# Loads around the first group's mixers in another order, and w_in in two halves by columns

### Which function is being tuned?

```python
h = rms_norm(x, g_mix)
u = h @ w_in + b_in                      # 1024 -> 1792: conv value | gate | q | k | v
y_conv = silu(layer_norm(depthwise_conv31(a * sigmoid(gate))))      # 512 channels
y_attn = windowed_gqa_with_sink(rope(q), rope(k), v, attn_sink)     # 8 heads, window 128
x = x + concat(y_conv, y_attn) @ w_out + b_out
x = x + memory_cross_attention(rms_norm(x), rms_norm(mem), ...)     # 256 memory rows, 4 heads
x = x + (silu(h2 @ w_gate) * (h2 @ w_up)) @ w_down                  # h2 = rms_norm(x), d_ff 2816
out = rms_norm(x, g_final)
```

### What was edited?

w_in is loaded and cast in two halves by columns: 0 to 768 (q, k, v; all 8 row blocks), then 768 to 1792 (conv value and gate); x of tile 1 is loaded between the halves. The q, k, v projections of tiles 0 and 1 both come before the first conv projection. A list `gate` holds the first output projection (group 0, tile 0) as an operation to wait for. The loads of group 1 (q, k, v, s_y, x) and the first four ring loads wait for it; group 1's s_y loads have a slack of 40 us. The SBUF places of the two sets of x tiles are swapped (set 0 was at 105 KB, over the second conv output buffer at 88 to 109 KB; set 1 was at 56). The cast that was issued just before each output projection and each memory score product is issued just after it.

```diff
-    wstage = [reg(7 * k if k < 6 else 170 + 7 * (k - 6), 7, F32, 1792) for k in range(KC)]
+    WCOL = ((0, 768), (768, 1792))
+    wstage = [[reg((7 * k if k < 6 else 170 + 7 * (k - 6)) + 3 * h, 3 + h, F32, WCOL[h][1] - WCOL[h][0]) for h in range(2)] for k in range(KC)]
+    w_in_b = [[Buf(w_in[k][1].atoms[0:3]) for k in range(KC)], [Buf(w_in[k][1].atoms[3:7]) for k in range(KC)]]
...
+    def load_win(k, h):
+        c0, c1 = WCOL[h]
+        dma("sp", wstage[k][h][0], w_in_d[:, k, c0:c1], [], [wstage[k][h][1]], (win_sem, win_sem2)[h][k], [wop])
...
-    for k in range(4):
-        load_win(k)
+    for k in range(KC):
+        load_win(k, 0)
     load_x(1)
-    for k in range(4, KC):
-        load_win(k)
+    for k in range(KC):
+        load_win(k, 1)
...
-    for k in range(4):
-        conv_win(k)
+    for k in range(KC):
+        conv_win(k, 0)
     build_t(0, bank_all)
-    for k in range(4, 6):
-        conv_win(k)
+    for k in range(KC):
+        conv_win(k, 1)
     build_t(1, bank_all)
-    for k in range(6, KC):
-        conv_win(k)
...
-        bq, bqb = a_proj(n, 0, 512)
-        bkv, bkvb = a_proj(n, 512, 256)
-        a_rope(n, bq, bqb, bkv, bkvb)
-        if n > 0:
-            a_qk(n - 1)
+        for n_ in {0: (0, 1), 1: ()}.get(n, (n,)):
+            bq, bqb = a_proj(n_, 0, 512)
+            bkv, bkvb = a_proj(n_, 512, 256)
+            a_rope(n_, bq, bqb, bkv, bkvb)
+            if n_ > 0:
+                a_qk(n_ - 1)
...
-    xres = [[mk((105, 56)[s_] + 4 * t, 4, F32, D) for t in range(4)] for s_ in range(2)]
+    xres = [[mk((56, 105)[s_] + 4 * t, 4, F32, D) for t in range(4)] for s_ in range(2)]
...
-            dma("sp", qT..., s_q[g], [q_g[g]], [qT_b], qT_sem, (), 0.0 if g else 30.0)
+            dma("sp", qT..., s_q[g], [q_g[g]], [qT_b], qT_sem, gate if g == 1 else (), 0.0 if g else 30.0)
...
-        yl_last[0] = dma("sp", ybuf(g, t)[0], s_y[...], ..., yt_sem[...])
+        yl_last[0] = dma("sp", ybuf(g, t)[0], s_y[...], ..., yt_sem[...], gate if g == 1 else (), 40.0 if g == 1 else 0.0)
...
-                dma("sp", xs[t][0], x_d[b * P:(b + 1) * P, :], [], [xs[t][1]], xres_sem[g % 2][t])
+                dma("sp", xs[t][0], x_d[b * P:(b + 1) * P, :], [], [xs[t][1]], xres_sem[g % 2][t], gate if g == 1 else ())
...
             def a():
+                st["b"] = proj(t, WO, ...)
+                if g == 0 and t == 0:
+                    gate.append(sc.ops[-1])
                 pace(g)
-                st["b"] = proj(t, WO, ...)
...
             def s_mm():
+                st["s"] = proj(t, WK, ...)
                 pace(g)
-                st["s"] = proj(t, WK, ...)
...
     for j in range(NSLOT):
-        ring_load(j, [wo_op, yl_last[0]])
+        ring_load(j, gate)
```

More of the change, by code:

```diff
@@ L442, in build_program, with conv_win @@
     win_sem = [DmaSem(nc, "win%d" % k) for k in range(KC)]
-    wstage = [reg(7 * k if k < 6 else 170 + 7 * (k - 6), 7, F32, 1792) for k in range(KC)]
[L445 to L451, removed]
+    WCOL = ((0, 768), (768, 1792))
+    wstage = [[reg((7 * k if k < 6 else 170 + 7 * (k - 6)) + 3 * h, 3 + h, F32, WCOL[h][1] - WCOL[h][0]) for h in range(2)] for k in range(KC)]
+    w_in_b = [[Buf(w_in[k][1].atoms[0:3]) for k in range(KC)], [Buf(w_in[k][1].atoms[3:7]) for k in range(KC)]]
+    win_sem2 = [DmaSem(nc, "wing%d" % k) for k in range(KC)]
+    def load_win(k, h):
+        c0, c1 = WCOL[h]
+        dma("sp", wstage[k][h][0], w_in_d[:, k, c0:c1], [], [wstage[k][h][1]], (win_sem, win_sem2)[h][k], [wop])
+    def conv_win(k, h):
+        sa, sb2 = wstage[k][h]
+        wa = w_in[k][0]
+        wb = w_in_b[h][k]
+        lo = WCOL[h][0]
+        for c0, c1, e in ((0, 288, "dve"), (288, 544, "act"), (544, 768, "pool")) if h == 0 else ((768, 1152, "dve"), (1152, 1472, "act"), (1472, 1792, "pool")):
             part = Buf([Atom()])
@@ L454, in conv_win @@
             if e == "dve":
-                o = sc.op("dve", lambda c0=c0, c1=c1: nc.vector.tensor_copy(wa[:, c0:c1], sa[:, c0:c1]), reads=[sb2], writes=[part], cost=0.55)
+                o = sc.op("dve", lambda c0=c0, c1=c1: nc.vector.tensor_copy(wa[:, c0:c1], sa[:, c0 - lo:c1 - lo]), reads=[sb2], writes=[part], cost=0.3 + 0.08 * h)
             elif e == "act":
-                o = sc.op("act", lambda c0=c0, c1=c1: nc.scalar.copy(wa[:, c0:c1], sa[:, c0:c1]), reads=[sb2], writes=[part], cost=0.7)
+                o = sc.op("act", lambda c0=c0, c1=c1: nc.scalar.copy(wa[:, c0:c1], sa[:, c0 - lo:c1 - lo]), reads=[sb2], writes=[part], cost=0.4 + 0.06 * h)
             else:
-                o = sc.op("pool", lambda c0=c0, c1=c1: nc.gpsimd.tensor_copy(wa[:, c0:c1], sa[:, c0:c1]), reads=[sb2], writes=[part], cost=1.3)
+                o = sc.op("pool", lambda c0=c0, c1=c1: nc.gpsimd.tensor_copy(wa[:, c0:c1], sa[:, c0 - lo:c1 - lo]), reads=[sb2], writes=[part], cost=0.5 + 0.22 * h)
             for a in wb.atoms:
@@ L614, in a_proj @@
         pairs = [(ones_pad[:], bpad[:, c0:c0 + w])] + [(ha[:, kc, :], w_in[kc][0][:, c0:c0 + w]) for kc in range(KC)]
-        o = sc.op("pe", mm_group(bk[:, 0:w], pairs), reads=[cb2, bpad_b, hb] + [w_[1] for w_ in w_in], writes=[bkb], cost=pe_cost(9, w))
+        o = sc.op("pe", mm_group(bk[:, 0:w], pairs), reads=[cb2, bpad_b, hb] + w_in_b[0 if c0 < 768 else 1], writes=[bkb], cost=pe_cost(9, w))
         a_last[0] = o
@@ L965, in f @@
         def f():
-            dma("sp", qT.rearrange("p a n -> p (a n)"), s_q[g], [q_g[g]], [qT_b], qT_sem, (), 0.0 if g else 30.0)
+            dma("sp", qT.rearrange("p a n -> p (a n)"), s_q[g], [q_g[g]], [qT_b], qT_sem, gate if g == 1 else (), 0.0 if g else 30.0)
             gs = sorted(set(b_ // 4 for b_ in range(b0, b1)))
-            dma("sp", kz[:, :, (b0 - lo) * P:(b1 - lo) * P], s_k[:, :, b0 * P:b1 * P], [k_g[k] for k in gs], [kz_b], kz_sem, (), 0.0 if g else 30.0)
-            dma("sp", vz[:, b0 - lo:b1 - lo, :], s_vv[:, b0:b1, :], [vv_g[k] for k in gs], [vz_b], vz_sem, (), 0.0 if g else 30.0)
+            dma("sp", kz[:, :, (b0 - lo) * P:(b1 - lo) * P], s_k[:, :, b0 * P:b1 * P], [k_g[k] for k in gs], [kz_b], kz_sem, gate if g == 1 else (), 0.0 if g else 30.0)
+            dma("sp", vz[:, b0 - lo:b1 - lo, :], s_vv[:, b0:b1, :], [vv_g[k] for k in gs], [vz_b], vz_sem, gate if g == 1 else (), 0.0 if g else 30.0)
             for t in range(2 if g else 4):
@@ L976, in build_program @@
     yl_last = [None]
+    gate = []
     def pace(g):
@@ L983, in y_load @@
         b = 4 * g + t
-        yl_last[0] = dma("sp", ybuf(g, t)[0], s_y[b * P:(b + 1) * P, :], y_b0 + (y_b1 if g else []), [ybuf(g, t)[1]], yt_sem[t % 2 + (2 if g == 0 and t > 1 else 0)])
+        yl_last[0] = dma("sp", ybuf(g, t)[0], s_y[b * P:(b + 1) * P, :], y_b0 + (y_b1 if g else []), [ybuf(g, t)[1]], yt_sem[t % 2 + (2 if g == 0 and t > 1 else 0)], gate if g == 1 else (), 40.0 if g == 1 else 0.0)
     def banks_free(n):
@@ L1218, in a @@
             def a():
+                st["b"] = proj(t, WO, [WO_b], lambda k: ymixT[:, k, t * P:(t + 1) * P], ymc_b + [yma_b[t]], True)
+                if g == 0 and t == 0:
+                    gate.append(sc.ops[-1])
                 pace(g)
-                st["b"] = proj(t, WO, [WO_b], lambda k: ymixT[:, k, t * P:(t + 1) * P], ymc_b + [yma_b[t]], True)
             def b():
@@ L1274, in s_mm @@
             def s_mm():
+                st["s"] = proj(t, WK, WK_b, lambda k: ha[:, k, :], [hb], False)
                 pace(g)
-                st["s"] = proj(t, WK, WK_b, lambda k: ha[:, k, :], [hb], False)
             def s_max():
```

### Where does the old version spend its time?

One profiled execution on the slowest core, in us unless ns is written; L12 is line 12 of the kernel. 1 busy time (PEld: TensorE's weight loads), 2 busy tenths in 40 slices (PEclk: granted clock), 3 DMA queues, 4 the chain that ended last, 5 costly groups with the idle time before them and its releaser, 6 DMA issues.

```text
span 2008.0 us, 34383 instructions; the slowest of 8 cores (1985.2 to 2008.0 us)
## 1 busy us (share of the span) xinstructions
PE 1846.9 (92%) x11516; PEld 974.5 (49%) x11516; DVE 1109.5 (55%) x2430; ACT 873.2 (43%) x1761; POOL 120.6 (6%) x206
## 2 busy tenths in 40 slices
PE   4989998863389999999999999999999999999997
PEld 2545557741135444544454455445444544544443
DVE  5657666553257546643854485467447644754442
ACT  4535534531155444544545354544445453545210
POOL 2100100000100000000000000000001000000000
PEclk7999998766699999999999999999999999999999
DMA  8898865789763316322622363163326223431542
GB/s 263 209 198 217 176 165 168 148 180 194 124 94 127 124 38 235 114 92 79 231 96 93 124 208 116 46 217 119 103 79 219 97 90 132 168 103 56 188 142 100
DMA packets 80934, 284.71 MB, mean 142 GB/s; under 512 B 7159, under 2 KB 38777, under 8 KB 62872
## 3 DMA queue, kind: packets, MB, share of 16 engines
q1 hardware_dynamic: 73592, 237.74, 37.0%
q0 software_dynamic: 2560, 27.99, 10.6%
q10 hardware_dynamic: 4608, 16.78, 2.0%
HBM read 273.16 MB, written 65.10 MB: 168 GB/s over the span
## 4 chain that ended last, share of the span: by engine, by line
PE 78%; DMA 7%; DVE 5%; issue 5%; SPq 3%; ACT 2%; DVEq 0%; ACTq 0%; POOL 0%; POOLq 0%
PE bank L369 52%; PE bank L1447 15%; PE bank L377 5%; DMA arena<-s_y 3%; SPq L359 3%; PE bank L778 2%; PE bank L1086 2%; DMA s_v<-arena 1%; DMA arena<-w_in 1%; PE bank L512 1%; ACT arena L390 1%; PE bank L1090 1%; DVE arena L1368 1%; DVE arena L1056 1%; DVE arena L1211 0%
## 5 line engine op out<-in xcount | busy, mean ns | idle before, releaser
L369 PE MATMUL bank<-arena 128*128 128x512 bf16 (+1 forms) x5724 | 1274.7, 375 | 13.3 <-DVE stat L394 6.6
L369 PEld LDWEIGHTS bank<-arena 128*128 128x128 bf16 x5724 | 555.1, 98 | 616.0 <-issue 38.8
L1447 PE MATMUL bank<-arena 128*128 128x512 bf16 x1408 | 323.2, 379 | 0.6 <-DVE arena L1458 0.6
L390 ACT ACTIVATE arena<-arena 128x1024 bf16<-128x1024 f32 x130 | 137.2, 1055 | 298.5 <-DVE arena L1458 148.6
L377 PE MATMUL bank<-ident,arena 128*128 128x128 bf16 x2080 | 158.1, 224 | 85.3 <-DVE arena L1211 27.2
L1120 ACT ACTIVATE arena<-bank,asm 128x384 bf16<-128x384 f32 (+1 forms) x256 | 146.8, 573 | 145.1 <-DVE asm L1108 128.8
L1447 PEld LDWEIGHTS bank<-arena 128*128 128x128 bf16 x1408 | 133.7, 98 | 149.6 <-issue 7.5
L1413 ACT ACTIVATE arena<-bank 128x512 f32<-128x512 f32 x176 | 105.3, 598 | 229.5 <-PE bank L369 229.0
L377 PEld LDWEIGHTS bank<-ident,arena 128*128 128x128 bf16 x2080 | 137.3, 100 | 130.4 <-issue 98.3
L1104 DVE TENSOR_REDUCE asm<-bank 128x1 f32<-128x384 f32 (+1 forms) x256 | 139.2, 544 | 64.1 <-PE bank L1090 55.0
L1211 DVE TENSOR_TENSOR arena<-bank,arena 128x512 f32<-128x512 f32 x128 | 88.3, 690 | 153.7 <-PE bank L369 122.1
(11 more groups left out here) (85 smaller groups left out, 1292.9 us busy)
## 6 DMA issues: line engine op xcount, KB each, us to landing
arena<-s_gu SPq DMA_DIRECT2D x88, 1024.0 KB, 4.9
arena<-x SPq DMA_DIRECT2D x64, 512.0 KB, 9.2
arena<-s_wd SPq DMA_DIRECT2D x32, 1024.0 KB, 5.0
out<-arena ACTq DMA_DIRECT2D x32, 512.0 KB, 4.0
arena<-s_wd SPq DMA_DIRECT2D x16, 768.0 KB, 4.2
s_gu<-w_gate_up POOLq DMA_DIRECT2D x11, 1024.0 KB, 13.5
s_mem<-w_memory POOLq DMA_DIRECT2D x8, 1024.0 KB, 13.4
arena<-s_mem SPq DMA_DIRECT2D x8, 1024.0 KB, 8.3
```

What stands on the lines that cost most here:

```text
L369: ins = nc.tensor.matmul(out_ap, l, r, start=(k == 0), stop=(k == n - 1))
L390: sc.op("act", lambda: nc.scalar.activation(junk, src, AF.Square, accum_out=st[:, 0:1]), reads=[srcb], writes=[junkb, stb], cost=1.26)
L1447: sc.op("pe", lambda t=t, bk=bk: nc.tensor.matmul(bk[:], actT[c][:, t * P:(t + 1) * P], w3[:, c - c0, :], start=(c == 0), stop=(c == NFC - ...
```

### How fast was the old version?

| | |
|---|---|
| time, median of 3 | 2018.51 us |
| profiled execution | 2009.25 us, span of its slowest core 2008.0 us |
| spans of the 8 cores | 1985.2 to 2008.0 us |
| PE busy | 1846.9 us (92%) |
| DVE / ACT / POOL busy | 1109.5 / 873.2 / 120.6 us |
| DMA | 284.71 MB, mean 142 GB/s |
| chain of waits, by engine | PE 78%, DMA 7%, DVE 5%, issue 5%, SPq 3% |

### What was expected?

Loads, with no engine full, were taken to decide at the start and around the first group's mixers. Savings of 46 us, 50 with the start's 4, less 14 given back, made net 36: 1982 us, range 1962 to 2004.

### What happened to the run time?

The kernel now needs 1.1% more time.

The changed kernel took 2044.65 us (median of 3 runs, 2035.85 to 2047.2) against 2018.51 us: ratio 1.0108, 95% interval 1.0082 to 1.0134. By the ratio it is slower by about 22 us (the two medians lie 26 us apart), where 36 us less were forecast. Any kernel on this chip has executions in a slower state of the chip; all times and ratios given here leave them out.

What follows compares the result with a forecast made beforehand.

Steps and rivals of the forecast that it cites:

- the 27.1 us wait for the first group's x: Around the first group's mixers: VectorE's 27.14 us wait for x was taken away whole, 27.1 us saved.
- 7 us of its 15.5 us wait: Around the first group's mixers: 7 us saved of VectorE's 15.49 us wait for the first group's s_y rows.
- the second group's 12.3 us wait: Around the mixers: VectorE's 12.28 us wait for the second group's s_y, taken away whole by planning its normalisation later.
- 14 us were set aside: First FFN: 14 us given back for its ring of four slots running behind and the second group's mixers starting later.
- The slower way that was named: First FFN waits longer, for weights requested after the first output projection and the later second group: 2030 us; slower 0.06.
- 46 us off: Around the mixers: the saving from the waits for x and both groups' s_y, 27.1, 12.3 and 7 us.
- The start was forecast 4 us faster: Before 40 us: q, k, v projections of two tiles fit ahead of w_in's end; at most 5.8 us moved, 4 counted.

Runs made afterwards that it cites:

- the kernel with the later plan: The changed kernel with the planned delay of the second group's first two s_y loads 100 us instead of 40, its last two 0: 2012.59 us, single run.

### Why was the prediction wrong?

The main cause of the loss is one new wait. VectorE, which runs in program order, stands 56.8 to 59.4 us on every core at the first bn_stats of the second group (the start of its layer norm of s_y, the convolution's result read back from DRAM). The s_y rows for it are loaded behind 4 MB of FFN weights, q, k, 2 MB of x and v, all released by the first output projection, while a burst of weight casts takes 72.3% of the transfer engines' time (540 to 580 us). The first group's memory attention comes after that bn_stats in the program, so every engine is idle (0.00 us busy from 540 to 580 us). With the same bytes released by the same operation, but q, k and s_y ahead of the weights and the planned delay of s_y left out, the ratio to the kernel before fell from 1.0108 to 0.9925, and the wait to 19 to 30 us. How much of that is the order and how much the delay was not run apart.

- **The stage was read rightly, and what was to be removed was removed in part.** The forecast said that loads decide between 440 and 560 us, and took away the 27.1 us wait for the first group's x: that wait is gone.
- **The first group's s_y did not come sooner.** 7 us of its 15.5 us wait were to be saved, since three loads of x would no longer stand ahead of it. It waits 15.8 us in the slowest core (13.5 to 18.0 on the cores): nothing was saved. In the kernel before those loads had landed by 445.8 us, and s_y came at 461.9, right after the 2 MB load of w_out (461.0) that is issued just ahead of it. In the changed kernel every x had landed (441.2 us) before the first s_y load was issued (443.9), and s_y still came only at 470.1, behind the same load of w_out (460.4) and beside a cast that ended at 470.4.
- **The step that failed: the second group's 12.3 us wait was taken away whole, on the word of the plan.** The delay of 40 us was read as "the normalisation comes later, so it will not wait". But the delay belongs to a plan made when the kernel is built, and holds back nothing on the chip. VectorE reaches bn_stats at 537.9 us, 50 us after the first output projection began (487.8 us), while the transfers ahead of s_y needed until 596.6 us. In SyncE's order of this kernel the s_y loads stand last. The second group's waits for s_y, 12.3 and 3.6 us before, became 58.8 us. With the delay at 100 us the bn_stats no longer waited, and a single run took 2012.6 us; the wait went to TensorE's first scores of the second group (43.0 us for k, which stood in the same line). With the wait for the output projection and the delay both taken off the second group's q, k, v and s_y, the wait of bn_stats went to the third s_y tile (50.2 us) and the ratio stayed at 1.0104. So neither that wait nor the delay by itself is the cause, but standing behind the weights while the casts run.
- **What was given back was looked for in the wrong place.** 14 us were set aside for the first FFN's ring of weights and the second group's later mixers. It was not the weights that came late, they stood first; it was the small loads behind them. From the first product of w_down to the end the traces differ by under 5 us. The slower way that was named (the FFN waits for weights requested too late, 2030 us) was wrong in mechanism, and its terms do not give its time: 46 us off and two waits of 27.14 us on make 2026.8 us. That it lies within 15 us of the 2044.65 measured is chance.
- **A stall that held the casts back was not seen.** The casts are released by the progress of TensorE. In the kernel before, during the 27 us stall for x GpSimd issued no cast between 490.0 and 526.9 us, and the last one in flight landed at 516.9 us. In the changed kernel the output projections released three casts of gate and up weights by 501.8 us (by 490.0 before), and the memory attention, with x there in time, five of w_down from 512.7 to 531.0 us, right over the loads it was about to need. With the six w_down casts moved into the first FFN, the wait fell to 7 to 13 us and the ratio from 1.0108 to 1.0038; not further, as the casts then met the second pair of s_y tiles, whose wait was 24.1 us. Order and casts are two handles on one wait, and each shortens it: s_y first without its delay by 37 us of the kernel's time, the casts by 14. The two are not independent, since with s_y first the w_down casts also came later, from 533.1 us. The change also issues each cast just behind a product instead of just before it; that was not run alone.
- **The start was forecast 4 us faster and made the kernel slower.** With w_in in halves and the q, k, v projections of two tiles first, and all else as before, the ratio was 1.0045 (1.0017 to 1.0073), about 9 us. The projections of tiles 0 and 1 do run while w_in still comes, as the forecast said, but the last block came later by as much. In the timeline of the kernel after:

```profile
10.83 7.16 SPq L359 DMA_DIRECT2D arena<-w_in  x8
...
18.96 7.79 SPq L359 DMA_DIRECT2D arena<-w_in  x8
...
48.89 0.64 POOL L465 CAST arena<-arena 128x320 bf16<-128x320 f32 x1 [0.58 <-DMA arena<-w_in]
...
49.89 0.58 PE L369 MATMUL bank<-arena,ones_pad 128*128 128x512 bf16 x1 [6.91 <-POOL arena L465]
```

  The last cast starts at 47.6 us in the middle of the cores instead of 41.1: 6.5 us lost, against the 5.8 us that two projections could save at most. The forecast held the end of w_in fixed. Between 10 and 40 us the cores moved 284 GB/s in the median instead of 295, in 2646 packets on the slowest core instead of 1706; that slower flow is worth about 1 us. The rest is what was moved ahead of w_in's end. Between 10 us and the last cast the cores moved 10.8 MB in the median instead of 9.0, and 1.8 MB more at the 284 to 336 GB/s of this time (336 in the last five us before 40) are 5 to 6 us, an estimate:

```profile
DMA packets 1609, 9.01 MB, mean 310 GB/s; under 512 B 173, under 2 KB 179, under 8 KB 1606
...
DMA packets 3337, 10.81 MB, mean 278 GB/s; under 512 B 418, under 2 KB 450, under 8 KB 3333
```

  (the DMA queues of the slowest core, before from 10 to 39.02 us, after from 10 to 48.89 us). The 4 KB packets among these, less those of w_in and of x of tiles 0 and 1, are 136 before and 561 after: loads that SyncE issued behind w_in, x of the later tiles first, got ahead of its end. Why they do so more when w_in comes in halves is open. The convolution begins at 332.7 us in the median instead of 325.5 (latest core 339.0 instead of 330.4). With the halves alone it begins 4.1 us later, and the median core ends 3.3 us later, so the 9 us (3 to 15 by the interval) need no further loss on the way.

The account, in the traces of the two kernels: the median core ends 28.2 us later (2003.6 and 2031.8 us). The convolution begins 7.2 us later, 16.3 us are added from there to the first product of w_down, and 4.7 us behind it. The 16.3 us agree with what VectorE's waits in the mixers' stage grew by (58.5 to 74.6 us on the slowest cores); the 4.7 us were not followed up. The ratio of the timed runs makes it 22 us in all. The loads around the mixers alone gave 0.74%, w_in in halves alone 0.45%, 24 us in sum.

### What carries over to other kernels?

When a wait is removed, look at what the engine released next and what it was holding back: a stall can be what keeps background transfers off the loads that the following stage needs. Put small loads that an in-order engine reaches soon ahead of the big ones that are only needed later, and not merely behind the same event; a delay in a static plan protects an engine only if the real transfer time is in it, with the traffic that runs beside the transfer. Splitting a load so that a part can start early pays only if its end does not move.

### What did the runs show of the hardware?

While casts of w_down were queued, the casts and the loads shared the 16 DMA engines packet for packet, and a cast packet took much longer. From the DMA queues of the kernel after, 540 to 580 us, inside the dead stretch:

```profile
DMA packets 1043, 5.64 MB, mean 141 GB/s; under 512 B 112, under 2 KB 292, under 8 KB 548
...
q0 software_dynamic: 526, 3.52, 72.3%
q1 hardware_dynamic: 517, 2.12, 27.1%
```

526 packets against 517, and 614 against 614 in the kernel with the later plan: one for one. This agrees with the Trainium skill, "DMA: Bandwidth & Descriptors", section "Queues, rings and completion order": each engine goes round the queues that have work and switches after a whole packet. But the time is not shared evenly: 0.723 x 16 x 40 us / 526 is 0.88 us for a packet of the f32 to bf16 casts of w_down, 0.271 x 16 x 40 / 517 is 0.34 us for one of the loads. So the loads get 2.12 MB in 40 us, 53 GB/s, beside a cast, and 361 GB/s (4.33 MB in 12 us) where the six casts were put off. The DMA share reads about 1.0 in both; it doesn't tell the two apart, and the GB/s beside it does.

So beside these casts a load costs by its packets and not by its bytes. From the same view, 532 to 545 us (the loads are FFN weights, in packets of 8 KB) and 569 to 580 us (the loads are k, in packets of 1.5 KB):

```profile
q0 software_dynamic: 148, 1.07, 64.6%
q1 hardware_dynamic: 145, 1.05, 34.1%
...
q0 software_dynamic: 160, 0.95, 75.3%
q1 hardware_dynamic: 159, 0.24, 24.3%
```

One for one in both, but 1.05 MB in 13 us against 0.24 MB in 11 us: 81 and 22 GB/s. The 384 KB of k took 20 us (569.3 to 589.5), the 1 MB of a weight load 13, and once the last of those casts had landed (590.2) the x, v and s_y still to come landed within 7 us.

It is not one for one everywhere. With casts of the gate and up weights in flight, which move most of their bytes in packets of 32 KB, the kernel before moved 144 cast packets and 596 load packets from 483 to 520 us. What made the difference was not settled.

TensorE's granted clock fell to 0.50, the lower of its two levels (1.2 of 2.4 GHz), in the dead stretches (500 to 520 us before, 560 to 580 us after); the first 16 matmuls of 512 columns after the long one took 5.96 us, where the same 16 took 3.61 us ten microseconds later.
